# Tile 1's weighted row sums moved from VectorE to TensorE in groups of four, and its products re-spread

### What is the reference?

```python
def peer_mixer(h, w_query, sub_keys, u_tab, v_tab):
    q = (x @ w_query).reshape(T, PEER_HEADS, 2, PEER_HALF)
    s = jnp.einsum('thpd,hpnd->thpn', q, sub_keys)
    s_top, i_top = lax.top_k(s, PEER_TOPK)
    ...
    gate = jax.nn.softmax(best_s, axis=-1)
    def block(args):
        a = jax.nn.gelu(jnp.einsum('td,thkd->thk', xb, u_tab[eb]), approximate=False)
        return jnp.einsum('thk,thkd->td', gb * a, v_tab[eb])
```

### What was edited?

All 128 rows of tile 1's sum go to TensorE in 32 groups of four rows. The row indices are regrouped so that a gather holds, in each partition, a row of one of 32 tokens; a block of weights that VectorE spreads over 32 columns (`spread_weights`, four blocks at a time in `acc` and `spare`) makes eight matmuls of 128x32 by 128x512 a group. Groups 0 to 15 stand among the query projections of blocks 1 to 3, the other 16 behind them. The products now stand ahead of mixes 2 to 7 (13 each), in the norms of the three tiles (10, 8 and 8 ahead, one in the middle of each), and the last 21 behind. The gelu is taken in halves.

```diff
@@ gpsimd
+            def tile_rows_in():
+                for r in range(SLOTS):
+                    if r % (SLOTS // 2) == 0:
+                        stage_products(r // (SLOTS // 2))
+                    row_in(row_slot(2, r), 0, r)
+                stage_sums()
+                for r in range(SLOTS):
+                    row_in(row_slot(3, r), 1, QG * (r % REPS) + r // REPS)
@@ tensor
+                def tile_group(q):
+                    if q == 0:
+                        claim_pair(4)
+                    if q % BUILD == 0:
+                        pe.wait_ge(blocks_ready, 1)
+                        pe.sem_inc(blocks_ready, -1)
+                    weights = tile_blocks[q // BUILD % 4].rearrange("p (q j t) -> p q j t", q=BUILD, j=REPS)
+                    for j in range(REPS):
+                        r = REPS * q + j
+                        pe.wait_ge(row_full[row_slot(3, r)], landed[l, 3, r])
+                    for half in range(2):
+                        for j in range(REPS):
+                            slot = row_slot(3, REPS * q + j)
+                            op = nc.tensor.matmul(banks[32 * j:32 * j + 32, 4 + half, :], weights[:, q % BUILD, j, :],
+                                                  row_buf[slot][:, half * CB:(half + 1) * CB],
+                                                  start=q == 0, stop=q == QG - 1, skip_group_check=True)
+                            if half:
+                                op.then_inc(row_free[slot], 1)
+                    if q % BUILD == BUILD - 1:
+                        pe.drain().then_inc(blocks_free, 1)
...
                         query_part(s, u)
                         if u:
                             score_part(4 * n + u - 1, u - 1)
+                        if n:
+                            for _ in range(1 + ((4 * n + u) % 3 == 0)):
+                                tile_group(summed)
+                                summed += 1
                     score_part(4 * n + 3, 3)
                     block_out(s)
                 spread(0, G2, 1)
-                pe.wait_ge(acc_done, 1)
...
-                add_sum(True, False)
-                pe.drain().then_inc(acc_free, 1)
-                for r in range(DIRECT, SLOTS):
...
-                    weighted_row(r % DIAGS, grow[r % ROWS], False, r == SLOTS - 1, row_free[r % ROWS])
+                for q in range(summed, QG):
+                    tile_group(q)
                 pe.drain().then_inc(to_act[4], 1)
@@ vector
+                def regroup(src, first, count):
+                    for j in range(REPS):
+                        for part in range(4):
+                            V.tensor_copy(wv[32 * part:32 * part + 32, QG * j + first:QG * j + first + count],
+                                          src[32 * j:32 * j + 32, 4 * first:4 * (first + count)]
+                                          .rearrange("p (q a) -> p q a", a=4)[:, :, part])
+                    dve.drain()
+                def weigh_tile(half):
...
+                    V.tensor_tensor(av[:, c], av[:, c], gates[0][:, c], ALU.mult)
+                    dve.drain()
+                    regroup(av, SEG * half, SEG)
 
                 mix(0)
-                for n in range(1, KD):
+                mix(1)
+                at = 0
+                for n in range(2, KD):
+                    one_dots(at, at + MIX_DOTS)
+                    at += MIX_DOTS
+                    if at - MIX_DOTS < SLOTS // 2 <= at:
+                        dve.drain().then_inc(dots_ready, 1)
                     mix(n)
-                    one_dots(SLOTS * (n - 1) // (KD - 1), SLOTS * n // (KD - 1))
-                dve.drain().then_inc(dots_ready, 1)
+                    if n == 2:
+                        sum_ids()
                 for t in range(2, NT):
+                    one_dots(at, at + NORM_DOTS[t - 2])
+                    at += NORM_DOTS[t - 2]
                     for h in range(2):
                         add_branch(t, h, 2 * (t - 2) + h, one_tile.bc, tmp_grp)
                     norm_stats(t)
+                    one_dots(at, at + 1)
+                    at += 1
...
-                V.tensor_tensor(wv, av, gates[0], ALU.mult).then_inc(wv_ready, 1)
+                one_dots(at, SLOTS)
+                dve.drain().then_inc(dots_ready, 1)
+                dve.sem_inc(blocks_free, 2)
+                weigh_tile(0)
+                for k in range(4):
+                    spread_weights(k, tile_blocks)
                 for t in range(2, NT):
                     norm_rows(x[:, t, :], x[:, t, :], small[:, 128 + 2 * t:129 + 2 * t], small[:, 144 + t:145 + t],
                               gain, base)
                 dve.drain().then_inc(x_normed, 1)
-                dve.wait_ge(acc_free, 1)
-                dve.sem_inc(acc_free, -1)
-                V.memset(acc, 0.0)
-                dve.drain()
-                one_sum(0, DIRECT)
-                dve.drain().then_inc(acc_done, 1)
+                weigh_tile(1)
+                for k in range(4, 8):
+                    spread_weights(k, tile_blocks)
                 choose(one_tile, gates[1])
```

More of the change, by code:

```diff
@@ L44 @@
 DIAGS = 4
-DIRECT = 96
+MIX_DOTS, NORM_DOTS = 13, (10, 8, 8)
 PAIRS = QH // 2
@@ L159, in build @@
         blocks = [acc[:, b * CB:(b + 1) * CB] for b in range(2)]
+        tile_blocks = blocks + [spare[:, b * CB:(b + 1) * CB] for b in range(2)]
         modrows = arena[:, 0:4 * P]
@@ L308, in build @@
         row_free = [sem(f"row_free{j}") for j in range(ROWS)] + slot_free
-        dots_ready, gelu_ready, wv_ready = sem("dots_ready"), sem("gelu_ready"), sem("wv_ready")
-        acc_done, x_normed = sem("acc_done"), sem("x_normed")
-        acc_free, ring_rows = sem("acc_free"), sem("ring_rows")
+        dots_ready, gelu_ready = sem("dots_ready"), sem("gelu_ready")
+        x_normed, ring_rows = sem("x_normed"), sem("ring_rows")
         tile_summed = sem("tile_summed")
@@ L397, in _ @@
             for s in w_free + sg_free + row_free + bank_free \
-                    + [acc_free, idx_taken, out_free]:
+                    + [idx_taken, out_free]:
                 pool.sem_inc(s, 1)
@@ L402, in _, with stage_products, stage_sums @@
             pool.sem_inc(blocks_free, 2)
-            def stage_rows(r):
-                c = slice(r, r + SLOTS // 2)
+            def stage_products(half):
+                c = slice(half * SLOTS // 2, (half + 1) * SLOTS // 2)
                 pool.wait_ge(idx_ready, 1)
                 pool.sem_inc(idx_ready, -1)
-                nc.gpsimd.tensor_copy(eidx[:, :, c].bitcast(U32), eid[:, :, c].bitcast(U32)
-                                      ).then_inc(idx_staged, 1)
+                nc.gpsimd.tensor_copy(eidx[:, 0, c].bitcast(U32), eid[:, 0, c].bitcast(U32)).then_inc(idx_staged, 1)
                 pool.wait_ge(idx_staged, 1)
                 pool.sem_inc(idx_staged, -1)
-                if r:
-                    pool.sem_inc(idx_taken, 1)
+            def stage_sums():
+                pool.wait_ge(idx_ready, 1)
+                pool.sem_inc(idx_ready, -1)
+                nc.gpsimd.tensor_copy(eidx[:, 1].bitcast(U32), eid[:, 1].bitcast(U32)).then_inc(idx_staged, 1)
+                pool.wait_ge(idx_staged, 1)
+                pool.sem_inc(idx_staged, -1)
+                pool.sem_inc(idx_taken, 1)
             def stage_half(half):
@@ L456, in ctx_rows_in @@
                 pool.sem_inc(reps_done, -1)
[L458 to L462, removed]
+            def tile_rows_in():
[6 more added lines that the diff above has]
+                    row_in(row_slot(3, r), 1, QG * (r % REPS) + r // REPS)
             for l in range(DEPTH):
                 ctx_rows_in()
-                single_rows(0, 0, SLOTS)
-                single_rows(1, 0, SLOTS)
+                tile_rows_in()
                 for t in range(2, NT):
@@ L869, in _ @@
                     act.drain().then_inc(sg_ready[f], 1)
+                gelu(0, SLOTS // 2).then_inc(gelu_ready, 1)
                 for t in range(2, NT):
@@ L872, in _ @@
                 for t in range(2, NT):
-                    if t == NT - 1:
-                        gelu(0, SLOTS).then_inc(gelu_ready, 1)
                     turned(hT[:, :, (t - 1) * P:t * P], 2 * (t % 2))
@@ L892, in _ @@
                         if u:
-                            if n == 0 and u == 1:
-                                act.wait_ge(x_normed, 1)
-                                act.sem_inc(x_normed, -1)
                             score_part(4 * n + u - 1, u - 1)
                     score_part(4 * n + 3, 3)
+                    if n == 0:
+                        gelu(SLOTS // 2, SLOTS).then_inc(gelu_ready, 1)
                 act.drain().then_inc(stage_ready, 1)
+                act.wait_ge(x_normed, 1)
+                act.sem_inc(x_normed, -1)
                 copy_out(bc2, 0)
                 load_norm(ln2, 2, ln2_full)
-                act.wait_ge(wv_ready, 1)
-                act.sem_inc(wv_ready, -1)
```

(53 more changed lines are left out.)

### What does the profiler show before the change?

How to read it: one execution, slowest core, us unless ns; L and a number is a source line. 1 busy time by engine, 2 the same in 40 slices (tenths; PEclk the granted TensorE clock), 3 DMA queues, 4 the chain that set the end, 5 groups by cost and what they waited for, 6 DMA issues and landing times. The chain is left out here.

```text
span 5434.0 us, 63669 instructions
## 1 busy us (share of the span) xinstructions
PE 4447.8 (82%) x18920; PEld 2384.5 (44%) x18920; DVE 3390.1 (62%) x6888; ACT 1506.6 (28%) x3912; POOL 2148.9 (40%) x1814
## 2 busy tenths in 40 slices
PE   7889998989595777777788899989895867777776
PEld 6556654555252322222265566545552523233222
DVE  2357886328788767754523578863287887676545
ACT  2112323510011333333321123245100123334333
POOL 0003235504756454455400032365047554445654
PEclk9999999999797999999998999999997989999999
DMA  7655557967989999999957455588679899999998
GB/s 275 258 202 188 172 171 290 337 232 286 365 332 342 420 420 420 412 420 418 394 217 271 172 204 162 194 301 317 228 299 358 331 344 420 418 413 421 420 416 343
DMA packets 299169, 1712.36 MB, mean 315 GB/s; under 512 B 34384, under 2 KB 44240, under 8 KB 178768
## 3 DMA queue, kind: packets, MB, share of 16 engines
q0 software_dynamic: 258048, 1342.29, 63.0%
q1 hardware_dynamic: 23712, 338.18, 16.7%
q10 hardware_dynamic: 17072, 27.83, 1.6%
HBM read 1694.53 MB, written 5.24 MB: 313 GB/s over the span
## 5 line engine op out<-in xcount | busy, mean ns | idle before, releaser
L431 POOL DMA_INDIRECT arena<-in_peer_uv,eidx x856 | 981.2, 1146 | 1117.5 <-POOLq L430 918.1
L980 PE MATMUL banks<-arena 128*128 128x512 f32 x896 | 496.6, 637 | 235.3 <-PEq L1614 234.1
L2336 DVE SCALAR_TENSOR_TENSOR arena<-arena 128x1024 f32<-128x1024 f32 x384 | 470.7, 1226 | 349.3 <-DMA arena<-in_peer_uv,eidx 339.0
L483 POOL DMA_INDIRECT arena<-in_peer_uv,eidx x384 | 496.3, 1293 | 481.1 <-POOLq L482 457.3
L953 PE MATMUL banks<-ring,arena 128*128 128x512 f32 x864 | 386.3, 602 | 114.2 <-PEq L935 114.2
L982 PE MATMUL banks<-arena 128*128 128x512 f32 x896 | 474.0, 611 | 0.0
L535 ACT ACTIVATE arena<-arena 128x1 f32<-128x1 f32 (+1 forms) x770 | 156.3, 203 | 1039.4 <-ACTq L534 1039.2
L546 ACT ACTIVATE arena<-ident,arena 128x128 f32<-128x128 f32 x832 | 333.6, 401 | 299.3 <-ACTq L545 295.8
L980 PEld LDWEIGHTS banks<-arena 128*128 128x128 f32 x896 | 154.3, 196 | 546.4 <-issue 545.7
L2336 DVE SCALAR_TENSOR_TENSOR ring<-ring,arena 128x1024 f32<-128x1024 f32 x192 | 235.4, 1226 | 213.7 <-DMA ring<-in_peer_uv,eidx 212.7
L2346 DVE SCALAR_TENSOR_TENSOR arena<-arena 128x1024 f32<-128x1024 f32 x256 | 306.4, 1225 | 95.9 <-DMA arena<-in_peer_uv,eidx 89.6
(11 more groups left out here) (319 smaller groups left out, 7532.5 us busy)
## 6 DMA issues: line engine op xcount, KB each, us to landing
ring<-in_wblk SPq DMA_DIRECT2D x160, 2048.0 KB, 8.4
arena<-in_peer_uv,eidx POOLq DMA_INDIRECT x1240, 11.7
arena<-arena ACTq DMA_DIRECT2D x64, 128.0 KB, 7.2
arena<-in_lnrows ACTq DMA_DIRECT2D x6, 1024.0 KB, 9.4
ring<-in_peer_uv,eidx POOLq DMA_INDIRECT x360, 12.4
arena<-in_sk ACTq DMA_DIRECT2D x4, 1024.0 KB, 8.0
hT<-in_peer_uv,eidx POOLq DMA_INDIRECT x192, 14.2
x<-in_x_sample ACTq DMA_DIRECT2D x1, 2048.0 KB, 28.5
```

The costliest lines, as they stand in the source:

```text
L431: nc.gpsimd.indirect_dma_start(row_buf[j], None, ins["peer_uv"], bass.IndirectOffsetOnAxis(ap=eidx[:, n, c:c + 1].bitcast(U32), axis=0)).t ...
L483: nc.gpsimd.indirect_dma_start(gslot[j], None, ins["peer_uv"].rearrange("(e h) d -> e (h d)", h=2), bass.IndirectOffsetOnAxis(ap=eidx[:, n ...
L980: nc.tensor.matmul(banks[:, b, :], diag[n], row[:, 0:CB], start=start, stop=stop, skip_group_check=True).then_inc(diag_used, 1)
L2336: V.scalar_tensor_tensor(u, u, 1.0, h2[:, t - 2, :], ALU.mult, ALU.mult, accum_out=av[:, r:r + 1])
```

### What were the times without the change?

| what | value |
|---|---|
| time, median of 3 runs (lowest to highest) | 5451.46 us (5450.15 to 5455.61) |
| profiled execution, its own time | 5435.86 us |
| its span | 5434.0 us |
| busy: PE, DVE, ACT, POOL | 4447.8, 3390.1, 1506.6, 2148.9 us |
| DMA | 1712.36 MB, mean 315 GB/s |
| a product of tile 1 (L2346, 128x1024) | x256, 1225 ns each |

### What was expected?

The prediction took two chains of nearly equal length, VectorE's queue and the gathers, to bound the kernel. Tile 2's indices about 14 us sooner per layer, 28 us for two, gave 5424 us, range 5395 to 5452.

### What happened to the run time?

The kernel now needs 0.55% more time.

The changed kernel takes 5480.09 us (median; 5477.93 to 5487.91) against 5450.81 us before: a ratio of 1.0055, 95% interval 1.0038 to 1.0073. It is slower by 29 us; 5424 us had been forecast. The profiled execution has a span of 5475.9 us (before: 5434.0).

The account below looks back on a forecast made before the run.

Parts of the forecast that it names:

- the 64 rows behind the query projections: Tile 1's sum behind the projections: 1.25 us a row at 420 GB/s, ending near 1720, so the gathers hold the gain.
- the wait for four rows out of eight slots: Inside the projections: with TensorE's clock falling, choose starts 20 us later than before, 5491 us; chance of slower 0.11.
- The output projection: On TensorE: starts some 42 us sooner, with 78 instead of 109 products ahead on VectorE.
- the forecast 1.92 us: Groups on TensorE: 32 of 1.92 us each, 31 us of them inside the projections.
- The choice: Behind the projections: starts near 1645 instead of near 1658 us, when the projections end with a few waits for rows.
- the projections began at 1494 instead of 1504: Query projections: start about 22 us sooner, near 1504, as products in the norms give back 36 us of VectorE time.
- the forecast had allowed about 7: Groups inside the projections: a few waits for rows move the projections' end from 1638 to about 1645.
- A term mis-sized without effect: VectorE's choose: starts near 1658 before the change, keeps its length, gives tile 2's indices near 1718 instead of 1732.
- the gain: Norms: about 29 products of 1.23 us there give back 36 us of VectorE time; projections start about 22 us sooner.

### Why was the prediction wrong?

**Main cause.** Tile 1's rows are gathered into eight slots, and a group of four gives its four slots back together. With two sets of four, issuing four gathers (4.7 us), their landing (5.4 us), TensorE's group (3.6 us at the lower of its two clocks) and 0.8 us until the next issue run one after the other in a ring of 14.45 us, two rings side by side. The 128 rows took 248 us at 303 GB/s (DMA engines 0.85 busy). With a third set of four slots and nothing else changed, they took 198 us at 375 GB/s, and the kernel took 5394.25 us instead of 5480.09. That is 49 us faster than the kernel before in the same runs (ratio 0.991, 95% interval 0.9894 to 0.9927). No run kept eight slots and changed only how many come back together, so what the fours cost beside the number of slots is read from the ring and not shown by itself.

**The step that failed.** The prediction priced the 64 rows behind the query projections at 1.25 us each, from the 420 GB/s that the profile shows in its fullest slices, and had them end near 1720 us. They took 115 / 64 = 1.80 us each and ended at 1766. This is the profile's row of rates in the kernel before, 40 equal slices of 136 us:

```profile
GB/s 275 258 202 188 172 171 290 337 232 286 365 332 342 420 420 420 412 420 418 394 217 271 172 204 162 194 301 317 228 299 358 331 344 420 418 413 421 420 416 343
```

The 420 GB/s belong to tiles 2 to 4, whose gathers are 1 MB each and whose eight slots come back one by one; the slices in which tile 1's sum runs (the 12th and 13th for layer 0) show 332 and 342. The prediction named the wait for four rows out of eight slots, but only as a risk inside the projections that would delay VectorE's choice of experts. The loss came behind the projections, in the gathers themselves; the choice was not delayed. That the price which the prediction gave for its risk, 5491 us, lies near the measured 5480 is luck: it was worked out from a choice that starts 20 us later, and the choice started 30 us sooner.

**What held, and what only seems to.** The output projection was forecast 42 us sooner and came 40 us sooner (1429.6 against 1470.1 us), or 47 us counted from the first gate matmul; the 31 products fewer ahead of it, at 1.23 us each, are 38 us. In layer 0 all but one of the 16 groups among the projections took the forecast 1.92 us. The choice was forecast to start near 1645 us and did at 1648, but through two errors that cancel: the projections began at 1494 instead of 1504, and the groups in them waited 18 us for rows where the forecast had allowed about 7.

**A term mis-sized without effect.** The prediction let the choice start near 1658 us in the kernel before and take 74 us. In fact VectorE's sum ended at 1678 (TensorE's closing matmuls at 1678.34 showed it) and the choice takes 53 us. So VectorE's chain gained more than forecast: the indices were ready at 1701 instead of 1731 us. None of it counted, since GpSimd's queue still held tile 1's gathers and took the indices at 1757.8 us, where it had been 1731.8 (19 us later, counted from the first gate matmul).

**The two parts of the change.** The products' new places alone made the kernel 36 us faster (5407.80 us); the groups of four alone made it 114 us slower (5557.71 us). The change joins a gain and a larger loss; its 29 us are less than 114 - 36 = 78 us, since the earlier projections let the groups start 35 us sooner in layer 0 than they do with the products in their old places (1526 against 1561 us). Counted from the first gate matmul of layer 0, the sum of the kernel before starts at 300 us and needs 198 us up to the taking of tile 2's indices; in the change it starts at 286 and needs 232, with the groups alone it starts at 326 and needs 229. The forecast saw the gain and took the loss for none.

**TensorE is a part of it, not the cause.** With half of each group's matmuls left out, 34 us came back (5446.04 us): a round was 12.7 instead of 14.45 us, shorter by just what TensorE no longer took, and the groups still waited for rows. Leaving the work whole and adding four slots gave back 86 us. (The kernel before was 7 us faster beside these two runs than beside the change; with that taken off, 27 and 79 us came back.)

**What a page says of one gather.** The Trainium skill, "DMA: Bandwidth & Descriptors", section "Anatomy of one DMA — SWDGE (gpsimd) path", puts a transfer at about 2.0 us plus its bytes at 436 GB/s; for 512 KB that is an estimate of 3.2 us. The trace does not agree: behind the projections these gathers took 5.4 us at the least and 6.0 in the median from issue to landing, with other gathers on their way at the same time. No run here varies the size of a gather alone, so the split into a fixed part and a part for the bytes is not shown.

### What carries over to other kernels?

When a consumer moves to another engine, count the buffers in units of what it gives back at once: eight slots freed by fours are two, and a stream through them runs at the sum of issue, landing and use, not at the DMA rate. Price a gather by the rate that the same slots and the same order of release show, not by the fullest slice of the profile. Then see which queue the next stage really stands in: an engine that ends 30 us sooner gains nothing if the gathers ahead in GpSimd's queue end later.

### What did the runs show of the hardware?

TensorE's clock fell where short groups stood with waits for DMA between them. The same eight matmuls took 1.92 us among the projections (granted clock 0.97 from 1520 to 1648 us, near the higher level of 2.4 GHz) and mostly 3.64 us behind them (3.3 in the mean), where the engine waited 1.4 to 6.9 us ahead of each group and the granted clock was 0.62, nearer to the lower level of 1.2 GHz. With twelve slots these waits came to 41 instead of 63 us, and the granted clock was 0.73. So a stream short of slots loses once more, since the slower group stands inside the ring: 3.64 - 1.92 = 1.7 us, as much as the round lost when half the matmuls were left out. The Trainium skill, "TensorE: Matmul & The Clock Gate", section "HAM oscillation — how this bites in real kernels", describes such a loop, in which the waits for DMA bring the lower clock back time and again; this trace agrees, 1.92 against 3.64 us.

With twelve slots GpSimd issued most of the tile's gathers one right after the other, 0.94 us each and 0.30 us apart, so 1.24 us a gather: close to the 1.39 us a row that was then reached behind the projections. The DMA engines were 0.98 busy there, so the runs do not tell which of the two sets the pace.
